# Interleaving the last out projection with a down pass, and running the last down pass row block by row block

### Which function is being tuned?

```python
x <- LN1(alpha*x + 0.5*FFN1(x))                      # FFN: (silu(x @ w_gate) * (x @ w_up)) @ w_down
z = x @ w_in                                         # q, k, v, lru input, lru gate, forget gate
fox = forgetting_attention(q, k, v, fg)              # causal, 8 heads of 64, bias from cumulated log f
rec = rg_lru(causal_depthwise_conv(z_lx), ...)       # linear recurrence over the sequence
lru = gelu(z_lg) * rec
x <- LN2(alpha*x + concat([fox, lru]) @ w_out)
x <- LN3(alpha*x + 0.5*FFN2(x))
# batch 8, sequence 4096, width 1024, FFN width 4096, fp32 in and out, one layer
```

### What was edited?

Two parts. First, the four ticks of tile 7's out projection are moved from behind tile 6's last down pass to its middle, after four of its eight chunks; both dh of the projection then use banks 4 to 7, one after the other, with the order of its ticks changed. Attention of tile 7 is spread over ticks 0 to 41 of the FFN and no longer over ticks 0 to 44. Tile 7's transposes wait for the down pass's evacuation too. Second, the eight chunks of tile 7's last down pass (dh = 1) are loaded at once into the space of `Vb`, which no one reads any more, and the pass runs one row block after the other, 32 matmuls each ("dl"), with evacuation, LN3 and store of a row block issued right behind it. The LN2 and LN3 parameters of tile 7 get space of their own in `kT`; these loads and the eight chunks are issued on SyncE's queue at the first out tick.

```diff
@@ -51,6 +51,7 @@
         self.out_rows = []
         self.in_rows = []
         self.x0t = None
+        self.b0 = 0
 
 
 class Item:
...
@@ -83,7 +84,10 @@
             out.append(Tick("gu", n, f=f, i=fc, chunks=(base + fc,)))
         for dh in range(2):
             for fb in range(8):
-                out.append(Tick("dn", n, f=f, i=fb, dh=dh, chunks=(base + 32 + dh * 8 + fb,)))
+                if (which, n, dh) != (2, NT - 1, 1):
+                    out.append(Tick("dn", n, f=f, i=fb, dh=dh, chunks=(base + 32 + dh * 8 + fb,)))
+        if (which, n) == (2, NT - 1):
+            out += [Tick("dl", n, f=f, i=tc, dh=1) for tc in range(4)]
         if which == 1:
             for tc in range(4):
                 out[47].lns.append((1, n, tc))
...
@@ -120,7 +124,13 @@
     def outp(n, first):
 
 
-        out = [Tick("out", n, dh=dh, i=i, chunks=(E_OUT + 2 * dh + 1 - i,)) for i in range(2) for dh in range(2)]
+        order = [(i, dh) for i in range(2) for dh in range(2)]
+        if first is None:
+
+            order = [(i, dh) for dh in range(2) for i in range(2)]
+        out = [Tick("out", n, dh=dh, i=i, chunks=(E_OUT + 2 * dh + 1 - i,)) for i, dh in order]
+        for tk in out:
+            tk.b0 = 4 if first is None else 4 * (1 - tk.dh)
         for tc in range(4):
             out[3].lns.append((2, n, tc))
         if first is not None:
...
@@ -187,19 +197,19 @@
         ticks += f2 + f1 + o + proj(i + 2, i + 1)
     f2 = ffn(2, NT - 2)
     lru(NT - 1, f2)
-    attend(NT - 1, free(f2, 0, 45))
+    attend(NT - 1, free(f2, 0, 42))
     o = outp(NT - 1, None)
     for tc in range(4):
         o[3].lnu.append((2, NT - 1, tc))
         o[3].lnv.append((2, NT - 1, tc))
         o[3].cast.append((2, NT - 1, tc))
-    ticks += f2 + o + [Tick("t2", NT - 1, i=tc) for tc in range(4)]
+    ticks += f2[0:44] + o + f2[44:48] + [Tick("t2", NT - 1, i=tc) for tc in range(4)]
     f2 = ffn(2, NT - 1)
     ln3(NT - 2, f2)
     for tc in range(4):
-        f2[47].lns.append((3, NT - 1, tc))
-        f2[47].lnu.append((3, NT - 1, tc))
-        f2[47].lnv.append((3, NT - 1, tc))
+        f2[40 + tc].lns.append((3, NT - 1, tc))
+        f2[40 + tc].lnu.append((3, NT - 1, tc))
+        f2[40 + tc].lnv.append((3, NT - 1, tc))
     ticks += f2
     for tk in ticks:
         tk.items.sort(key=lambda x: x[0])
...
@@ -360,6 +370,16 @@
     uA = xT[:, 0, :, :].rearrange("p a b -> p (a b)").bitcast(F32).rearrange("p (c n) -> p c n", c=4)
     uB = xT[:, 1, :, :].rearrange("p a b -> p (a b)").bitcast(F32).rearrange("p (c n) -> p c n", c=4)
 
+    kflat = kT[:].rearrange("p a b -> p (a b)")
+    lnB7 = kflat[:, 0:4096].bitcast(F32).rearrange("p (w n) -> p w n", w=2)
+    lnC7 = kflat[:, 4096:8192].bitcast(F32).rearrange("p (w n) -> p w n", w=2)
+    wlast = Vb[:].rearrange("p a b -> p (a b)").rearrange("p (k n) -> p k n", k=8)
+
+    def params(w, n):
+        if n == NT - 1 and w > 1:
+            return lnB7 if w == 2 else lnC7
+        return lnB if w == 2 else lnA
+
     def lru16(c):
         return lx[:, c, 0:256].bitcast(BF16)
 
...
@@ -398,6 +418,7 @@
     n_px = [0] * (len(ticks) + 1)
     n_po = [0] * (len(ticks) + 1)
     n_t1 = [0] * (len(ticks) + 1)
+    n_dd = [0] * (len(ticks) + 1)
     n_t2 = [0] * (len(ticks) + 1)
     lnA_cnt = {}
     for t, tk in enumerate(ticks):
...
@@ -407,6 +428,7 @@
         n_po[t + 1] = n_po[t] + (4 if k == "out" and tk.i == 1 else 0)
         n_t1[t + 1] = n_t1[t] + (k == "t1")
         n_t2[t + 1] = n_t2[t] + (k == "t2")
+        n_dd[t + 1] = n_dd[t] + (4 if k == "dn" and tk.i == 7 else 0)
         ends = k == "dn" and tk.dh == 1 and tk.i == 7
         n_ln[t + 1] = n_ln[t] + len(tk.lns)
         if ends:
...
@@ -579,6 +601,8 @@
                 f, dh, fb = tk.f, tk.dh, tk.i
                 w = ws[:, tk.m % NSLOT, :]
                 for tc in range(4):
+                    if fb == 0 and dh == 1 and n_po[t]:
+                        pe.wait_ge(sm["d_out"], n_po[t])
                     if fb == 0:
                         if dh == 0:
                             pe.wait_ge(sm["h_done"], 32 * f + (31 if tc < 2 else 32))
...
@@ -593,6 +617,14 @@
                         ins.then_inc(sm["s_dn"], 1)
                 if fb < 7:
                     ins.then_inc(sm["s_dnc"], 1)
+            elif k == "dl":
+                tc = tk.i
+                if tc == 0:
+                    pe.wait_ge(sm["wl_full"], 128)
+                pe.wait_ge(sm["d_dn"], 8 * tk.f + tc + 1)
+                for fc in range(32):
+                    ins = mm(bank(tc), hT[:, fc, tc * 128:tc * 128 + 128], wlast[:, fc // 4, (fc % 4) * 512:(fc % 4) * 512 + 512], fc == 0, fc == 31)
+                ins.then_inc(sm["s_dn"], 1)
             elif k == "t1":
                 tc = tk.i
                 if n > 0:
...
@@ -654,6 +686,7 @@
                 tc = tk.i
                 pe.wait_ge(sm["a_lx"], n_px[t])
                 pe.wait_ge(sm["d_out"], 8 * n + 5 + tc)
+                pe.wait_ge(sm["d_dn"], n_dd[t])
                 pe.wait_ge(sm["a_cast2"], 4 * n + tc + 1)
                 for dc in range(8):
                     ins = eng.transpose(out=bank16(tc)[:, dc * 128:dc * 128 + 128], in_=xb[:, tc, dc * 128:dc * 128 + 128], identity=ident[:])
...
@@ -665,6 +698,8 @@
                     if dh == 0:
                         pe.wait_ge(sm["d_sums"], 4 * n + 4)
                         pe.wait_ge(sm["a_ocp"], 4 * n + 4)
+                    elif tk.b0 == 4:
+                        pe.wait_ge(sm["d_out"], 8 * n + 4)
                     else:
                         pe.wait_ge(sm["d_dn"], 8 * (last_ffn(t) + 1))
                         pe.wait_ge(sm["a_lx"], n_px[t])
...
@@ -673,7 +708,7 @@
                 for tc in range(4):
                     for q in range(4):
                         mix = qT[:, q, tc * 128:tc * 128 + 128] if i == 1 else lru16(q)[:, tc * 128:tc * 128 + 128]
-                        ins = mm(bank(4 * (1 - dh) + tc), mix, ws[:, tk.m % NSLOT, q * 512:q * 512 + 512], i == 0 and q == 0, i == 1 and q == 3)
+                        ins = mm(bank(tk.b0 + tc), mix, ws[:, tk.m % NSLOT, q * 512:q * 512 + 512], i == 0 and q == 0, i == 1 and q == 3)
                     if i == 1:
                         ins.then_inc(sm["s_out"], 1)
                 if i == 0:
...
@@ -845,21 +880,25 @@
             xs = xres[:, n % 2, tc, :]
             if w == 2:
                 dv.wait_ge(sm["lnBg_full"], 16 * (n + 1))
+            elif (w, n) == (3, NT - 1):
+                dv.wait_ge(sm["lnC_full"], 32)
             else:
                 dv.wait_ge(sm["lnAg_full"], lnA_cnt[(1 if w == 1 else 2, n)])
             dv.wait_ge(sm["d_mv"], ln_cnt(w, n, tc))
-            eng.scalar_tensor_tensor(out=xs, in0=xs, scalar=mv[:, tc, 0:1], in1=(lnB if w == 2 else lnA)[:, 0, :], op0=ALU.subtract, op1=ALU.mult).then_inc(sm["d_xg"], 1)
+            eng.scalar_tensor_tensor(out=xs, in0=xs, scalar=mv[:, tc, 0:1], in1=params(w, n)[:, 0, :], op0=ALU.subtract, op1=ALU.mult).then_inc(sm["d_xg"], 1)
 
         def shift(w, n, tc):
 
             xs = xres[:, n % 2, tc, :]
             if w == 2:
                 dv.wait_ge(sm["lnBb_full"], 16 * (n + 1))
+            elif (w, n) == (3, NT - 1):
+                dv.wait_ge(sm["lnC_full"], 32)
             else:
                 dv.wait_ge(sm["lnAb_full"], lnA_cnt[(1 if w == 1 else 2, n)])
             dv.wait_ge(sm["p_rstd"], ln_cnt(w, n, tc))
             dv.wait_ge(sm["d_xg"], ln_cnt(w, n, tc))
-            eng.scalar_tensor_tensor(out=xs, in0=xs, scalar=rs[:, tc, 1:2], in1=(lnB if w == 2 else lnA)[:, 1, :], op0=ALU.mult, op1=ALU.add).then_inc(sm["d_x"], 1)
+            eng.scalar_tensor_tensor(out=xs, in0=xs, scalar=rs[:, tc, 1:2], in1=params(w, n)[:, 1, :], op0=ALU.mult, op1=ALU.add).then_inc(sm["d_x"], 1)
 
         def down_evac(f, dh, tc):
             w, n = PL.which_f[f]
...
@@ -984,11 +1023,15 @@
                 if dh == 0:
                     for tc in range(4):
                         half_stats(w, nn, 0, tc, "d_dn", 8 * f + tc + 1)
+            elif k == "dl":
+                down_evac(tk.f, 1, tk.i)
+                for a in tk.lns:
+                    stats(*a)
             elif k == "out" and tk.i == 1:
                 dh = tk.dh
                 for tc in range(4):
                     dv.wait_ge(sm["s_out"], 8 * n + 4 * dh + tc + 1)
-                    evac(n, bank(4 * (1 - dh) + tc), dh, tc, 1.0 / ALPHA, "d_out")
+                    evac(n, bank(tk.b0 + tc), dh, tc, 1.0 / ALPHA, "d_out")
                 if dh == 1:
                     for tc in range(4):
                         half_stats(2, n, 0, tc, "d_out", 8 * n + tc + 1)
...
@@ -1134,7 +1177,16 @@
 
                 sp.wait_ge(sm["s_dnc"], n_dnc[t])
                 load_ln(lnA, ln_of(tk.f)[0], "lnAg_full", "lnAb_full")
-            if k == "out" and tk.dh == 0 and tk.i == 0:
+            if k == "out" and tk.dh == 0 and tk.i == 0 and n == NT - 1:
+
+                sp.wait_ge(sm["s_pv"], PL.p_end[(n, 3)])
```

(13 more changed lines are left out.)

### Where does the old version spend its time?

The page is one execution under the profiler, slowest core; times in us unless marked ns, Lnnn a source line. Parts: engine busy times, 40 slices in busy tenths (PEclk is TensorE's granted clock), DMA queues, the critical chain, the costliest instruction groups (busy, mean ns, idle before and its releaser), DMA issues.

```text
span 3741.9 us, 53007 instructions; the slowest of 8 cores (3727.7 to 3741.9 us)
## 1 busy us (share of the span) xinstructions
PE 3572.2 (95%) x17872; PEld 1507.6 (40%) x18224; DVE 1621.2 (43%) x2255; ACT 1375.5 (37%) x2231; POOL 323.3 (9%) x759
## 2 busy tenths in 40 slices
PE   7989999999999999999999999999999999999898
PEld 3434444434444444444444443433433334333343
DVE  2235554535436354444444444443443443434353
ACT  1033243223333153332543325434355442666310
POOL 1111111101110011001000010000100000000000
PEclk9999999999999999999999999999999999999999
DMA  9978989998886667655454543345433454222343
GB/s 178 186 153 179 191 147 173 195 242 194 179 189 205 189 171 173 182 180 163 128 167 152 175 152 114 127 144 169 152 113 120 143 162 150 97 80 89 113 163 130
DMA packets 160535, 589.94 MB, mean 158 GB/s; under 512 B 18064, under 2 KB 18064, under 8 KB 159248
## 3 DMA queue, kind: packets, MB, share of 16 engines
q1 hardware_dynamic: 117936, 428.94, 33.8%
q0 software_dynamic: 42336, 157.58, 26.4%
HBM read 669.57 MB, written 74.45 MB: 199 GB/s over the span
## 4 chain that ended last, share of the span: by engine, by line
PE 84%; DMA 7%; issue 3%; DVE 3%; ACT 2%; DVEq 0%; another core or an unknown queue 0%; ACTq 0%; POOL 0%; POOLq 0%; SPq 0%
PE pbig L488 84%; DMA ws<-wch 5%; DMA wscr<-ws 1%; ACT Pt L688 1%; DVE xT L883 1%; ACT sg L688 1%; DVE xres L827 0%; ACT tx L688 0%; DVE stat L831 0%; DVE xres L862 0%; PE pbig L659 0%; PE pbig L604 0%; ACT xT L688 0%; DVE u L889 0%; DVE xres L851 0%
## 5 line engine op out<-in xcount | busy, mean ns | idle before, releaser
L488 PE MATMUL pbig<-xT,ws 128*128 128x512 bf16 x8983 | 2055.4, 380 | 55.1 <-DMA xT<-xt 20.4
L488 PEld LDWEIGHTS pbig<-xT,ws 128*128 128x128 bf16 x9216 | 863.9, 98 | 1132.0 <-issue 161.1
L488 PE MATMUL pbig<-ws,hT 128*128 128x512 bf16 x3996 | 905.2, 379 | 19.1 <-DMA ws<-wch 9.7
L688 ACT ACTIVATE Pt<-pbig,biasT 128x512 bf16<-128x512 f32 (+3 forms) x1152 | 687.3, 650 | 536.0 <-PE pbig L488 534.9
L688 ACT ACTIVATE sg<-pbig 128x512 f32<-128x512 f32 x512 | 305.7, 597 | 1140.9 <-PE pbig L488 1133.6
L959 DVE SCALAR_TENSOR_TENSOR sg<-sg,pbig 128x512 f32<-128x512 f32 x512 | 350.9, 685 | 858.1 <-ACT sg L688 857.4
L488 PEld LDWEIGHTS pbig<-ws,hT 128*128 128x128 bf16 x4096 | 386.6, 98 | 498.0 <-issue 53.5
L976 DVE TENSOR_TENSOR hT<-sg,pbig 128x512 bf16<-128x512 f32 x512 | 351.9, 687 | 354.3 <-PE pbig L488 342.4
L827 DVE SCALAR_TENSOR_TENSOR xres<-pbig,xres 128x512 f32<-128x512 f32 x192 | 127.6, 685 | 546.4 <-PE pbig L488 546.1
L488 PE MATMUL pbig<-qT,kT 64*128 64x512 bf16 (+3 forms) x1152 | 242.0, 368 | 12.5 <-ACT Pt L688 7.0
L1033 POOL DMA_DIRECT2D ws<-wch x284 | 152.8, 539 | 1112.8 <-PE pbig L488 928.3
(11 more groups left out here) (76 smaller groups left out, 1146.5 us busy)
## 6 DMA issues: line engine op xcount, KB each, us to landing
ws<-wscr SPq DMA_DIRECT2D x596, 512.0 KB, 3.4
ws<-wch POOLq DMA_DIRECT2D x284, 512.0 KB, 10.8
wscr<-ws SPq DMA_DIRECT2D x110, 512.0 KB, 10.2
hT<-lnp SPq DMA_DIRECT2D x48, 512.0 KB, 7.6
xres<-x SPq DMA_DIRECT2D x32, 512.0 KB, 5.3
out<-xres SPq DMA_DIRECT2D x32, 512.0 KB, 5.7
xT<-xt POOLq DMA_DIRECT2D x8, 1024.0 KB, 12.4
wgate_sb<-wgate POOLq DMA_DIRECT2D x1, 256.0 KB, 15.4
```

The costliest lines, as they stand in the source:

```text
L488: return eng.matmul(out, lhsT=lhsT, rhs=rhs, start=start, stop=stop)
L688: return eng.activation(out=out, in_=in_, func=func, **kw)
```

### How fast was the old version?

| | |
|---|---|
| time, median of 3 runs | 3747.05 us |
| profiled execution, its own time | 3743.47 us |
| its span, slowest core (core 2) | 3741.9 us |
| TensorE busy in the span | 3572.2 us (95%) |
| share of the chain that ended last | PE 84%, DMA 7%, issue 3%, DVE 3%, ACT 2% |
| TensorE waits from 3500 us to the end | 14.7 us in 4 waits on ScalarE's casts, 3.0 us in 1 wait on its copies of the transposes |
| granted TensorE clock, 3521 to 3557 us | 0.76 |
| granted TensorE clock, 3557 to 3724.5 us | 0.99 |
| VectorE, mean of one: evacuation of a bank (L827) | 685 ns |
| VectorE, mean of one: statistics (L831), gain (L851), shift (L862) | 681, 1279, 1280 ns |

### What happened to the run time?

The kernel needs nearly the same time, 0.31% less.

The change makes the kernel faster by 0.31%: the ratio to the kernel before is 0.9969, 95% interval 0.9958 to 0.9979, which on 3747 us is 11.6 us (7.9 to 15.7). The median of all executions is 3736.18 us. 20 us had been forecast. Some executions of either kernel are lengthened by a lower TensorE clock on one die; the ratios leave them out.

A forecast was written before the change was run, and what follows sets the result against it. TensorE was taken to bound the kernel nearly everywhere; savings of 10.7 us between out projection and tile 7's FFN and 9.4 us behind the last matmul, together 20 us (0.5%), gave 3727 us, range 3717 to 3740.

The forecast's parts named there:

- both places of the gain: Where TensorE stands still near the end: out projection to tile 7's FFN, 10.7 us saved; last matmul to end, 9.4.
- Tail: Last matmul to the end of the stores: only the last row block's 8.0 us stay of 17.4, saving 9.4.
- 0.4 us between VectorE's instructions: In the last row block's chain: 0.4 us in all between evacuation, statistics, gain and shift.
- The attention, packed into three ticks fewer, leaves TensorE's work as it was: Tile 7's attention during tile 6's second FFN: the packing leaves TensorE's work unchanged; no cost was counted.
- A stall of up to 3 us there would fall into the slack: Twelve added loads take 18 us, the ring holds about 20; a stall up to 3 us fits before the evacuations.
- VectorE's chain behind the projection: Down pass evacuations follow LN2 and transposes wait: transposes begin near 19.3 us after the projection, the FFN near 24.7.
- The wait of the projection's second half for its banks: In tile 7's out projection: the second half waits 0.9 us for its banks.
- The clock: FFN's first 49 matmuls took 12.48 instead of 10.74 us after the long pause; a shorter pause gives 0.6 back.
- the forecast sum of 501.8: Forecast total in us of six stretches, from tile 6's last transposes to the span's end; 521.6 before.
- The slower outcome that had been named: The 6 MB burst, on all cores at once, moves at about 90 GB/s; ring dry some 45 us, time 3772 us.

### Why the forecast missed by size

The direction and both places of the gain were right. Two terms were not: waits of the packed attention, put at nothing, and the stall behind the block of loads, put into slack. The forecast was 20 us, measured were 11.6 by time and 12.6 by the stretches. The outcome's main cause is the shorter tail: with the last down pass row block by row block and nothing else changed, the time from the last matmul to the end fell from 17.4 to 8.8 us (mean; 8.8 on every core), and the whole end of the program by 8.8 us. The rest, some 3.8 us, is what is left of moving the out projection.

Point by point:

- **Tail: 9.4 us forecast, 8.6 measured.** Right in kind, 0.8 us too much. The sum had 0.4 us between VectorE's instructions, which holds only if GpSimd's two small instructions for the reciprocal root finish under VectorE's gain. They don't: the first, an addition and multiplication, took 0.19 us in the kernel before next to VectorE's statistics and 1.28 us under the gain in the changed one, so the shift came 0.92 us late. The kernel before had shown it under its own gains (core 2, 3728 to 3732 us; start us, us):

```profile
3728.83 3.68 DVE L851 SCALAR_TENSOR_TENSOR xres<-xres,mv,hT 128x1024 f32<-128x1024 f32 x3
3729.02 1.14 POOL L1045 TENSOR_SCALAR rs<-mv 128x1 f32<-128x1 f32 x1 [0.80 <-DVE mv L841]
3730.32 1.40 POOL L1047 TENSOR_TENSOR rs<-rs,carry 128x1 f32<-128x1 f32 x1
```

  The Trainium skill, GPSIMD Engine Reference, 1. Specifications, says that GpSimd shares its SBUF interfaces with VectorE and meets contention with instructions that have two SBUF inputs. The gain has two and the statistics one, and the trace agrees.
- **"The attention, packed into three ticks fewer, leaves TensorE's work as it was": the step that failed most.** The work is the same and the waits are not. The four ticks that moved behind the out projection are 13.8 us of matmuls, yet the stretch ahead of it became only 9.65 us shorter (301.14 to 291.49). The kernel before with only the attention packed into 39 ticks instead of 42 showed it alone: 3.9 us longer, 36 waits on the exponentials where there were some 22, and a ratio of 1.0016 (1.0005 to 1.0027). What makes the new waits is the distance between the attention's steps, two score matmuls each, counted in the FFN's matmuls between them. Each step fills two banks that ScalarE's exponentials must have emptied, 1.27 us for the pair. Steps only 4 matmuls behind the last went from 12 to 48, because more ticks hold four steps, and their waits from 2.3 to 6.6 us in all (core 0), while the other waits on the exponentials fell from 4.6 to 4.2. With the same 39 ticks and the steps spread evenly over all of their matmuls, 21 stand so close, and the stretch was 3.2 us shorter than with the change as it is. The forecast counted TensorE's work and put its waits at nothing, without looking at the distances.
- **"A stall of up to 3 us there would fall into the slack": right for a stall so short, but the stall was longer.** Twelve loads of 512 KB, four of parameters and the eight chunks of the last down pass, stand as one block in the queue ahead of the loads of the weight ring. They were priced at the 350 GB/s of the best slice, 18 us, within the 20 us that the ring holds. In fact the burst and the ring's own loads moved 8.0 MB in 28.5 us on core 0, 280 GB/s, since the burst began at a low rate there and ring chunks shared the engines; the first ring load behind it landed 20.5 us after its issue. TensorE waited 2.5 to 6.6 us. On the core that waited 2.5 us the stretch from the out projection to the transposes was 19.0 us, as on every core when the eight chunks were loaded later or one per tick. On two cores that waited 3.6 us it was 20.3, and on the core that waited 6.6 us 24.1. The clock took part of the slack: without the burst TensorE waits 5.2 us ahead of the transposes, and still 1.05 us when it comes there late, so some 4.2 us were free. Behind a wait of 3.6 us the next 32 matmuls took 8.8 us instead of 7.1, and behind 6.6 us they took 9.6, at a granted clock of 0.73, the weights loaded every 0.43 us as at the 1.2 GHz level. The forecast had no term for that. Mean cost against the same kernel with the eight chunks one per tick: 2.4 us between out projection and FFN. That run moved more bytes in the same time without a wait, so the cause is that eight chunks stood in the queue ahead of the one that TensorE needed, not the volume.
- **VectorE's chain behind the projection: 24.7 us forecast, 24.1 measured** where nothing else interfered. The step that the evacuations of the late down pass stand behind LN2 on VectorE, and that the transposes wait for them, is right: without the burst TensorE waited 5.2 us for just that. The 0.6 us too much lie half ahead of the transposes (19.3 forecast, 19.0 measured) and half behind their start (5.4 and 5.1); the four transposes, no longer paced by the casts, took 1.95 to 3.6 us where they had taken 4.6 with the pauses between them.
- **The wait of the projection's second half for its banks:** 0.9 forecast, 0.95 measured, and the stretch grew by 1.1 us.
- **The clock: 0.6 us back forecast, 0.6 measured, and that is luck.** The last FFN took 167.7 us before and 167.1 with the change (means), but 168.4 with only the packing added, where nothing in the FFN had changed, so 0.6 us is within the scatter. On core 0 the FFN still began at a low clock (0.83 granted over its first 10 us) and took 167.6 us. Two cores took 165.7 and 165.9 us, one of them behind a wait of 6.3 us; with the chunks one per tick five cores did. Whether the stall took some of the clock's gain away stays open.

The sum closes: 4.4 us more than forecast ahead of the projection, of which the packing alone showed 3.9, 0.2 us in the projection, 1.9 us behind it (the burst's 2.45 less the 0.55 by which VectorE's chain was shorter) and 0.8 us in the tail are 7.3 us; between the forecast sum of 501.8 and the measured 509.0 lie 7.2. By time the kernel gained 11.6 us, with an interval of 7.9 to 15.7 that holds the 12.6 of the stretches. The slower outcome that had been named, a ring dry for some 45 us at 90 GB/s, has the right place and far too large a size.

### What carries over to other kernels?

- When work is squeezed into fewer slots, count the distances between neighbours and not the load: a step that needs a buffer back can wait if it comes about as soon as the consumer's two instructions take (here 1.27 us, some 4 matmuls with their scores; 21 of 48 such steps waited), even with the consumer a third idle.
- A block of prefetches in one queue delays every later load of that queue by its whole length. Price it with a rate below the best slice (280 GB/s was had here, 350 assumed) and compare that with the depth of the ring behind it, or issue it one piece for each load that the ring makes anyway.
- Finishing the last pass row block by row block costs no matmul, needs room for all eight chunks at once, and leaves one block's chain in the tail in place of four; it is the part of this change that gave most, and it gave it on all cores alike.

### What did the runs show of the hardware?

- The rate of one core's DMA depends on the moment. By its own time core 5 reached the burst 9.3 us earlier than core 0 did; DMA view of core 5, 3504 to 3532 us in slices of 0.7 us:

```profile
GB/s 0 23 240 363 258 287 275 351 415 398 328 357 439 404 439 404 445 375 351 392 322 275 334 293 328 298 316 304 363 275 287 351 298 345 316 363 322 351 334 357
```

It moved up to 445 GB/s at first and 275 to 363 from 3518 us on, and it waited least, 2.5 us. The Trainium skill, HBM Reference, Specifications (TRN2), states that a core streaming alone gets more than its share and that each of two cores of a domain gets about 358 GB/s when both stream. The fall on core 5 and the 327 GB/s of core 0 would fit that; which core shares with which, and what it was doing then, no run here shows.
- The same four parameter loads, each one row of 4 KB repeated on 128 partitions, took 9.3 us to landing on core 0 (median, slices from 44 to 289 GB/s) and 7.1 us on core 5 (240 GB/s and more from the third slice on). So the loads by themselves do not make the slow start; what did on core 0, no run here shows.
- A GpSimd instruction on 128 x 1 elements took 0.19 us beside VectorE's statistics and 1.14 to 1.28 us, about the length of VectorE's own instruction, beside its gain.
